# Hybrid Hyena and retention block: a first stage with packed constants, radix-2 filter transforms and interleaved side work

### What is the reference?

```python
mod = silu(c) @ w_ada + b_ada                       # 6 x 2048: shift, scale, gate, twice
h = rmsnorm(x, g_pre_m) * (1.0 + scale_m) + shift_m
# filter of the long convolution, for L = 1024 and L = 256
z = concat([t, cos(w * f), sin(w * f)])             # 33 features of each position
h_ = sin(freq[1] * (sin(freq[0] * (z @ w1 + b1)) @ w2 + b2))
h_ = (h_ @ w3 + b3) * exp(-t * abs(decay))          # forward and backward, 2 orders, 1024 channels
k = concat([h_fwd, 0, reversed(h_bwd[1:])])
kf = rfft(k / (sum(abs(k)) + 1e-6))
y = irfft(rfft(u, 2 * L) * kf) + u * bias           # fftconv, used twice
# then retention (8 heads), gates, output projection, a second norm and a gated ConvFFN
```

### What was edited?

The small constants arrive in two packed loads (`mpack`, `cpack`); the filter's two sine layers need only the first of them and the positions. The positions are sorted, even ones first, so that `f2` transforms the even and the odd half of the taps apart and gets two frequencies from their sum and difference; the cosine and sine matrices are half as large. The bias of the convolution is added to tap 0 ahead of the transform. The taps' weights of a block are asked for one block earlier. The scaling of x goes from ACT to DVE, and its root is taken by Ln and Exp on ACT. `weave` places the steps of `f2`, of `f1` of the next block and of `side` (modulation, x tiles, and the modulation of `hT`) among each other in proportion, and the tables of retention among the steps of its first head.

```diff
+def _even_odd(n):
+    return np.concatenate([np.arange(0, n, 2), np.arange(1, n, 2)])
...
 def _filt_mats(freq_n, L, npos):
+    j = _even_odd(npos).astype(np.float64)
+    th = np.pi / L * np.outer(j, freq_n.astype(np.float64) + 0.5)
+    on = (j < L)[:, None]
+    return ((np.where(on, np.cos(th), 0.0) / (2 * L)).astype(np.float32),
+            (np.where(on, -np.sin(th), 0.0) / (2 * L)).astype(np.float32))
...
-        m["zT"] = z
+        order = np.concatenate([_even_odd(TG), TG + _even_odd(256)])
+        z, t = z[:, order], t[order]
+        m["zT"] = np.ascontiguousarray(z)
...
+    def w3load(cb):
+        if cb < 8:
+            S.dma("sp", w3s[cb % 2][:], din["w3b"][cb], w=w3s[cb % 2].b)
+            S.dma("sp", adec[cb % 2][:], din["decb"][cb:cb + 1, :].partition_broadcast(128), w=adec[cb % 2].b)
+
+    xq = {"n": 0}
+
+    def xload():
+        ti = xq["n"]
+        if ti < NT:
+            S.dma("sp", xin[ti % 2][:], din["x"][ti * 128:(ti + 1) * 128, :], w=xin[ti % 2].b)
+            xq["n"] += 1
...
+    S.dma("sp", mpack[:], din["mpack"], w=mpack.b)
+    S.dma("sp", zT[:], din["zT"], w=zT.b)
+    S.dma("sp", cpack[:], din["cpack"], w=cpack.b)
+    w3load(0)
+    xload()
+    xload()
+    S.dma("pool", cfP[:], din["cfP"].rearrange("p (t f) -> p t f", f=128), r=cpack.b, w=cfP.b)
+    S.dma("pool", sfP[:], din["sfP"].rearrange("p (t f) -> p t f", f=128), w=sfP.b)
+    w_open("0")
+    S.dma("pool", cfG[:], din["cfG"].rearrange("p (t f) -> p t f", f=512), w=cfG.b)
+    S.dma("pool", sfG[:], din["sfG"].rearrange("p (t f) -> p t f", f=512), w=sfG.b)
...
+    S.op("act", lambda e: e.activation(sf[:], cT[:], AF.Silu), r=[CB], w=sf.b)
+
+    def const_ops():
+        yield
+        S.op("dve", lambda e: e.tensor_copy(ident_b[:], ident_f[:]), r=[CB], w=[CB])
...
+    def mlp():
+        for layer in range(2):
+            for c, (c0, n_) in enumerate(CG):
...
+                S.op("act", lambda e: e.activation(dst, ar[:, 0:n_], AF.Sin), r=ar.b, w=[dB])
+                yield
...
+    def ret_cols():
+
+        S.op("act", lambda e: e.activation(lg[:], lg[:], AF.Exp, scale=-1.0), r=[CB], w=[LGB])
...
+        S.op("act", lambda e: e.activation(zcol[:, 0:8], lg[:, 0:8], AF.Exp, scale=retpc[:, 0:1]), r=[LGB], w=zcol.b)
+        S.op("act", lambda e: e.activation(cdcol[:], lg[:], AF.Exp, scale=retpc[:, 2:3]), r=[LGB], w=cdcol.b)
...
+    def weave(*gens):
+
+        gens = [[g_, n_, 0] for (g_, n_) in gens]
+        top = max(n_ for (_, n_, _) in gens)
+        for k in range(top):
+            for it in gens:
+                while it[0] is not None and it[2] * top < it[1] * (k + 1):
+                    it[2] += 1
+                    if next(it[0], "end") == "end":
+                        it[0] = None
+        for it in gens:
+            while it[0] is not None and next(it[0], "end") != "end":
+                pass
+
...
-    def rstd(ss_ap, bufs, eps_ap, scale):
+    def rstd(ss_ap, bufs, eps_ap, scale, by_log=False):
+        if by_log:
+            S.op("act", lambda e: e.activation(ss_ap, ss_ap, AF.Ln, bias=eps_ap, scale=scale), r=bufs + [CB], w=bufs)
+            S.op("act", lambda e: e.activation(ss_ap, ss_ap, AF.Exp, scale=-0.5), r=bufs, w=bufs)
...
-    def x_front(ti, src, srcb, xnt, ss):
+    def x_front(ti, src, srcb, xnt, ss, by_log=False):
         S.op("act", lambda e: e.activation(xnt[:], src, AF.Square, accum_out=ss[:, ti:ti + 1]), r=srcb + [ss.b[ti]], w=xnt.b + [ss.b[ti]])
-        rstd(ss[:, ti:ti + 1], [ss.b[ti]], eps[:, 0:1], 1.0 / D)
-        S.op("act", lambda e: e.activation(xnt[:], src, AF.Copy, scale=ss[:, ti:ti + 1]), r=srcb + [ss.b[ti]], w=xnt.b)
+        rstd(ss[:, ti:ti + 1], [ss.b[ti]], eps[:, 0:1], 1.0 / D, by_log)
+        S.op("dve", lambda e: e.tensor_scalar(xnt[:], src, ss[:, ti:ti + 1], None, ALU.mult), r=srcb + [ss.b[ti]], w=xnt.b)
 
...
     def f1(cb):
         i_ = cb % 2
-        S.dma("sp", w3s[i_][:], din["w3b"][cb], w=w3s[i_].b)
-        S.dma("sp", adec[i_][:], din["decb"][cb:cb + 1, :].partition_broadcast(128), w=adec[i_].b)
+        w3load(cb + 1)
...
             S.op("act", lambda e: e.activation(A_[:], H_[:], AF.Abs), r=H_.b, w=A_.b)
...
-        S.op("dve", lambda e: e.tensor_scalar(ne[:], pbank[5][:, :], FILTER_EPS, None, ALU.add), r=PB(5), w=ne.b)
+        yield
+
+    def f1_end(cb):
+
+        i_ = cb % 2
+        S.op("dve", lambda e: e.tensor_scalar(ne[:], pbank[5][0:1, :], FILTER_EPS, None, ALU.add), r=PB(5), w=ne.b)
+        S.op("dve", lambda e: e.tensor_tensor(br[:].rearrange("p (g c) -> p g c", c=256), ne[:].rearrange("p (g c) -> p g c", c=256),
+                                              adec[i_][0:1, 512:768].unsqueeze(1).to_broadcast([1, 2, 256]), ALU.mult),
+             r=ne.b + adec[i_].b, w=br.b)
         for g in range(2):
-            S.op("dve", lambda e: e.scalar_tensor_tensor(bnr[i_][:, g * 256:(g + 1) * 256], ne[:, g * 256:(g + 1) * 256], sel[:, 2 + g:3 + g],
-                                                         adec[i_][:, 512:768], ALU.mult, ALU.mult), r=ne.b + adec[i_].b + [CB], w=bnr[i_].b)
+            S.op("dve", lambda e: e.tensor_tensor(s_bf[i_][0:1, g * 8, :], br[:, g * 256:(g + 1) * 256], hrow[g][:], ALU.add),
+                 r=br.b + hrow[g].b, w=[s_bf[i_].b[g * 8]])
         for q in range(4):
             S.op("pe", lambda e: e.matmul(pbank[2][:, q:q + 1], ne[0:1, q * 128:(q + 1) * 128], ones_f[0:1, 0:1], start=True, stop=True),
...
+    def f2(cb):
+
+        i_ = cb % 2
+        f1_end(cb)
         yield
...
         for gt in range(5):
+            ne_, cm, sm, t0, f0 = (4, cfG, sfG, 0, gt * 128) if gt < 4 else (1, cfP, sfP, 8, 0)
+            for par in range(2):
+                for (m_, x_, hf) in ((cm, s_bf[i_], 0), (sm, d_bf[i_], 1)):
+                    for k in range(ne_):
+                        tt = par * ne_ + k
+                        S.op("pe", lambda e: e.matmul(pbank[3 + par][:, hf * 256:(hf + 1) * 256], m_[:, tt, f0:f0 + 128], x_[:, t0 + tt, :],
+                                                      start=(k == 0), stop=(k == ne_ - 1)),
+                             r=m_.b + [x_.b[t0 + tt]], w=PB(3 + par), sig=(k == ne_ - 1))
+            S.op("act", lambda e: e.activation(Cs[:], pbank[4][:, :], AF.Copy), r=PB(4), w=Cs.b)
+            v3 = lambda a: a.rearrange("p (r o c) -> p r o c", o=2, c=128)
             for fp in range(2):
...
-                     r=[pbh[bank][0]] + bnr[i_].b, w=[Kst.b[0]])
-                S.op("act", lambda e: e.activation(Kst[:, :, 1, gt, fp * 128:(fp + 1) * 128],
-                                                   pbank[bank][:, 256:512].rearrange("p (o c) -> p o c", c=128), AF.Copy),
-                     r=[pbh[bank][1]], w=[Kst.b[1]])
-                yield
+                for ri in range(2):
+                    S.op("dve", lambda e: e.tensor_tensor(Kst[:, :, ri, gt, fp * 128:(fp + 1) * 128], v3(pbank[3][:, :])[:, ri], v3(Cs[:])[:, ri],
+                                                          ALU.subtract if fp else ALU.add), r=PB(3) + Cs.b, w=[Kst.b[ri]])
+            yield
         S.dma("sp", kscr[cb], Kst[:].rearrange("p o r g f -> p (o r g f)"), r=Kst.b, w=[KSCR[cb]])
 
...
+    def side(mods, tiles, groups):
+
+        for c in mods:
+            mod_acc(c, 2, (0,))
+            yield
+            mod_acc(c, 2, (1,))
+            yield
+            mod_fin(c, 2, mrow0)
+            if c == 7:
+                for v in range(2):
+                    S.op("dve", lambda e: e.scalar_tensor_tensor(vec[:, 0, v, :], modT[:, 16:32, v], 1.0, gnorm[:, 0, :], ALU.add, ALU.mult),
+                         r=[CB] + MODB[0:8], w=vec.b)
+            yield
+        for ti in tiles:
+            x_front(ti, xin[ti % 2][:], xin[ti % 2].b, xn[ti % 2], ssx, True)
+            xload()
+            yield
+            for half in range(2):
+                x_trans(xn[ti % 2], half, half)
+                x_evac("act" if half else "dve", ti, half, half, hT)
+                yield
+        for g in groups:
+            for k in range(4):
+                modulate(hT, g, 0, MODB[0:8], range(4 * k, 4 * k + 4))
+                yield
+
+    weave((mlp(), 6), (const_ops(), 4))
...
+    weave((f1(0), 11), (side((0,), (0, 1), ()), 9))
+    plan_ = [((1,), (2, 3), ()), ((2, 3), (4,), ()), ((4,), (5,), ()), ((5, 6), (6,), ()), ((7,), (7,), ()),
+             ((), (8,), (0,)), ((), (9,), (1,)), ((), (), (2,))]
     for cb in range(8):
-        drive(f1(cb + 1) if cb < 7 else None, f2(cb))
-        mod_acc(cb, 2)
...
+        m_, t_, g_ = plan_[cb]
+        jobs = [(f2(cb), 6), (side(m_, t_, g_), 3 * len(m_) + 3 * len(t_) + 4 * len(g_))]
+        if cb < 7:
+            jobs.append((f1(cb + 1), 11))
+        weave(*jobs)
...
-    tables()
+            S.op("act", lambda e: e.activation(xi_bc[:, 2 * h, :], rcv(4), AF.Exp, scale=lf), r=rct.b + [LGB], w=[xi_bc.b[h]])
+            S.op("act", lambda e: e.activation(xi_bc[:, 2 * h + 1, :], rcv(5), AF.Exp, scale=lb), r=rct.b + [LGB], w=[xi_bc.b[h]])
```

(192 more changed lines are left out.)

58 lines of the change are left out of this document (2 added, 56 removed).

### Where does the old version spend its time?

The page is one execution under the profiler, slowest core; times in us unless marked ns, Lnnn a source line. Parts: engine busy times, 40 slices in busy tenths (PEclk is TensorE's granted clock), DMA queues, the critical chain, the costliest instruction groups (busy, mean ns, idle before and its releaser), DMA issues.

```text
span 3448.9 us, 43806 instructions; the slowest of 8 cores (3430.3 to 3448.9 us)
## 1 busy us (share of the span) xinstructions
PE 2869.4 (83%) x15470; PEld 1516.2 (44%) x15470; DVE 1446.9 (42%) x3116; ACT 1046.2 (30%) x2047; POOL 116.0 (3%) x223
## 2 busy tenths in 40 slices
PE   1876575878787887886999999899999999999495
PEld 0443343434334444443555544455555555544142
DVE  2543344455555666664222224455555555300102
ACT  0444352344444222221111114444444444200000
POOL 0000000000000000000000000000000000000000
...
GB/s 143 40 77 105 106 62 100 59 108 68 82 80 118 78 88 80 66 89 43 72 57 55 74 137 144 96 61 61 61 60 62 61 61 61 108 128 133 159 110 177
DMA packets 61377, 304.31 MB, mean 88 GB/s; under 512 B 7551, under 2 KB 19519, under 8 KB 31848
## 3 DMA queue, kind: packets, MB, share of 16 engines
...
...
## 4 chain that ended last, share of the span: by engine, by line
PE 69%; DVE 11%; DMA 9%; ACT 6%; issue 4%; SPq 1%; DVEq 0%; ACTq 0%; POOL 0%; POOLq 0%
PE pb L1516 22%; PE pb L1598 10%; PE pb L1397 8%; PE pb L1214 6%; PE pb L990 4%; PE pb L1405 4%; PE pb L830 3%; PE pb L718 2%; PE pb L775 2%; PE pb L1443 2%; PE pb L1303 2%; DMA xin0x<-x 1%; DMA xh1x<-xmd 1%; DMA w3s0x<-w3b 1%; DMA w3s1x<-w3b 1%
## 5 line engine op out<-in xcount | busy, mean ns | idle before, releaser
L1516 PE MATMUL pb<-h,ring 128*128 128x512 bf16 (+1 forms) x4224 | 765.9, 345 | 13.2 <-DVE h L760 8.9
L1516 PEld LDWEIGHTS pb<-h,ring 128*128 128x128 bf16 x4224 | 414.3, 98 | 363.8 <-issue 16.8
L990 PE MATMUL pb<-ring,hT 128*128 128x512 bf16 x1280 | 305.5, 395 | 45.8 <-ACT Gs0x L1012 28.1
L1397 PE MATMUL pb<-hT,ring 128*128 128x512 bf16 (+1 forms) x1536 | 287.1, 345 | 0.0
L1214 PE MATMUL pb<-hT,ring 128*128 128x512 bf16 (+1 forms) x1152 | 233.3, 358 | 0.0
L1598 PE MATMUL pb<-ring,actB 128*128 128x512 bf16 x1000 | 222.4, 379 | 0.0
L990 PEld LDWEIGHTS pb<-ring,hT 128*128 128x128 bf16 x1280 | 125.9, 101 | 192.7 <-issue 68.5
L1397 PEld LDWEIGHTS pb<-hT,ring 128*128 128x128 bf16 x1536 | 150.8, 98 | 128.7 <-issue 3.4
L1598 PE MATMUL pb<-ring,actA 128*128 128x512 bf16 x640 | 141.7, 383 | 51.3 <-DVE f L1612 51.3
L1443 PE MATMUL pb<-ring,merged 128*128 128x512 bf16 x640 | 146.4, 389 | 18.5 <-DVE h L753 10.7
L1525 ACT ACTIVATE uraw<-pb 128x512 f32<-128x512 f32 (+1 forms) x264 | 137.7, 521 | 67.5 <-DVE ob L1175 32.8
...
## 6 DMA issues: line engine op xcount, KB each, us to landing
...
```

Of the source, the lines that this page charges most:

```text
L990: S.op("pe", lambda e: e.matmul(pbank[bank][:, :], hT[:, kc, ti * 128:(ti + 1) * 128], wv[:, kc % 8, :], start=(kc == 0), stop=(kc == 15)) ...
L1397: S.op("pe", lambda e: e.matmul(pbank[b0 + i_][:, 0:n_], wg[:, kc, i_ * 128:(i_ + 1) * 128], hT[:, kc, c0:c0 + n_], start=(kc == 0), stop= ...
L1516: S.op("pe", lambda e: e.matmul(ps, wv[:, kc, p * 128:(p + 1) * 128], h2[:, kc, c0:c0 + n_], start=(kc == 0), stop=(kc == 15)), r=wb + [h2 ...
```

### How long did it take before?

| what | value |
|---|---|
| time, median of 3 (lowest to highest) | 3453.54 us (3452.94 to 3457.86) |
| time of the profiled execution | 3449.89 us |
| its span, slowest core | 3448.9 us (cores 3430.3 to 3448.9) |
| mean granted TensorE clock by core | 0.920 to 0.924 |
| busy, whole span: PE, DVE, ACT | 83%, 42%, 30% |
| 0 to 117 us: PE, DVE, ACT busy, clock | 34.6, 35.7, 19.1 us, 1.00 |
| 117 to 545 us: PE, DVE, ACT busy | 311.3, 162.4, 186.8 us |
| 545 to 600 us: PE, DVE, ACT busy, clock | 16.7, 29.9, 15.9 us, 0.66 |

### What did the forecast say?

Load waits (opening, taps' weights, retention constants) bound the first stage, with TensorE setting the rounds between. Savings of 45, 76, 64 and 25 us, together 210, less 35 give 175: 3453.5 to 3278 us; no range, rival about 3470 us.

### Did it help?

Change in run time: -3.2%.

The changed kernel takes 3338.5 to 3355.4 us (the kernel before 3452.9 to 3457.9): 0.968 of the time of before, 95% interval 0.963 to 0.973, some 110 us less. The forecast was 3278 us, 175 us less. The profiled execution of the changed kernel took 3339.18 us.

A forecast was written before the change was run, and what follows sets the result against it.

The forecast's parts named there:

- The opening: Start of the first stage, 49.3 us behind constants and x on the DMA queue: two small loads take some 45 us off.
- The taps' weights: Filter rounds: weights asked for a block earlier hide 19 us in each of four rounds, about 76 us.
- Radix 2: Transform in the filter rounds: matmuls halved, 8 us a round, 64 us in all if TensorE still sets the pace.
- the 8 of the forecast: Transform in a filter round: ten steps of 1.75 us become about half, saving 8 us a round.
- Waits among the woven streams: Filter rounds: three engines carry some 30 us each in program order; waits between them give back perhaps 35 us.
- The stretch before the first head: From 547 to 594 us: 25 us taken back, with side work woven in and retention tables beside the first head.
- 65.9 us for a round: First stage: a round of the eight takes 65.9 us and holds a 19.2 us wait for the taps' weights.
- The strongest fear: Woven streams wait, a round stays near 66 us, tables stall the first head: about 3470 us; no chance given.

### Why was the prediction right in its direction and some 65 us too low?

The main cause of the measured gain of some 110 us is that the first stage waits less for loads. With the taps' weights asked for one block earlier and nothing else changed, the old kernel took 3402.5 us, some 51 us less than before. The packed constants and the early start of the sine layers bring the first block of taps 44.8 us forward (69.9 us against 114.7): the chain's wait for these loads ended at 61.9 us and now ends at 17.7. No run put the opening back alone, so this part is read from the two traces. By the traces the first head of retention frees its weights 116 us earlier: 45 us in the opening, 56 in the seven rounds of the filter stage (a round transforms one block of taps while the next is built), 15 behind them. All that radix 2, its butterfly (the sums and differences that join the two half transforms), the moved x scaling and the interleaving do to the seven rounds adds up to nothing: they take 345.2 us, and 345.4 us in the old kernel with the early weights alone.

Term by term:

- **The opening, 45 us forecast: 44.8 measured.** The sine layers need two small loads, and no longer stand behind all the others.
- **The taps' weights, 76 us forecast, some 51 measured.** The mechanism was right; the term was mis-sized. The chain of waits gave each load 18 to 19 us, but each of the four rounds with such a wait became only 13 to 14 us shorter (65.3 to 66.4 us, then 51.6 to 53.2). The chain follows the load from the moment that released it, and part of that time goes on other work. In the waits of the old kernel TensorE had waited for a load at most 13.1 us, and that was nearly what was won.
- **Radix 2, 64 us forecast "if TensorE still sets the pace", about 20 measured: the step that failed.** With the full transform put back into the changed kernel it took 3360.9 us, 0.974 of the old time against 0.968. TensorE alone does not set the pace any more. In the old kernel a pair (transform and taps without side work) took 39.1 us at a granted clock of 0.92, with TensorE busy for 31.7; with half the transform matmuls, and the side work kept out, it took 38.3 to 42.9 us at 0.70 to 0.77, with TensorE busy for 27.6 to 31.4. In the five rounds that also give TensorE modulation matmuls the halved transform saved 6.9 to 8.5 us each, about the 8 of the forecast; in the two without it the rounds were 3 and 6 us longer than with the full one. Two things go with the lost saving. First, a ring of waits: TensorE's transform, ACT's copy of one half, four DVE operations that add and subtract the halves, then the next taps' product, which stands behind them in DVE's program order and on which ACT and TensorE wait in turn. DVE waited 65 us for that copy in the seven rounds. With the butterfly placed one step of the taps later in program order, and the transform given to the weave in eleven steps instead of six, that wait fell to 19 us, the rounds by 24 us and the time to 3316.2 us: 45 us less than with the full transform, so that most of the forecast's 64 came back (one execution). Second, the clock: with gaps between its matmuls TensorE was granted its lower level (1.2 of 2.4 GHz) for part of a round; 16 transform matmuls took 1.76 us in some steps and 3.43 in others. How the loss divides between ring and clock was not separated. The size had a small slip too: only eight of the ten steps hold 16 matmuls, two hold four, so half of them is an estimated 7.4 us a round and not 8.
- **Waits among the woven streams, 35 us given back in the forecast.** With the full transform the changed kernel's rounds took 373.0 us, 27.6 more than in the old kernel with the early weights: so much does all else in the change cost the rounds, and radix 2 wins it back. That this comes near 35 doesn't show the forecast's reason, for it holds more side work too. The interleaving itself gains: with the side work behind each pair the kernel took some 43 us more than the changed one.
- **The stretch before the first head, 25 us forecast, 14.8 measured.** What was won is a shorter wait for the retention constants, 14.4 us where it had been 27.5. The tables left the front of the head, but among its steps Exp and Silu change ACT's function table twice a step, 1.28 us each; the head up to its last weight use took 55 us where it had taken 37. With the tables in front again the same point came at 516.8 us against 514.6. The Trainium skill says, in "ScalarE: Activation LUTs", section "What ACT_TABLE_LOAD costs", that such a load takes about 1283 ns and a drain of about 1380 ns more at every switch. The trace agrees on the load (1.28 us) and shows no such drain: the operation before ends at 459.84 us, the load starts at 459.85 and the next operation at 461.15.

Together the terms were 45 + 76 + 64 - 35 + 25 = 175 us; they came to 45 + 56 + 15 = 116 us at that point of the trace, with radix 2 and the weave inside the rounds' 56, and to some 110 us in the time. The forecast took 65.9 us for a round; only four of the rounds were that long, and the mean of seven was 57.4. The strongest fear, that a round would stay near 66 us, was wrong: the rounds took 45.5 to 53.2 us.

What stays open: which part of all else in the change costs the rounds those 27.6 us. The modulation of `hT` may be one: 32 of its 48 DVE operations (13.2 us) now stand in the rounds, where all had run beside the wait for the retention constants. The scaling of x on DVE may be another. No run isolated either.
